# A new order of products, drains and exponentials in the rounds of a bidirectional gated delta rule scan

### Which function is being tuned?

```python
def gated_delta_rule_chunked(q, k, v, g, beta):
    ...
    lower = jnp.where(tri_strict, jnp.einsum("bhnid,bhnjd->bhnij", k_beta, k) * decay, 0.0)
    a_mat = jnp.eye(GDN_CHUNK) + lower
    sol = lax.linalg.triangular_solve(a_mat, rhs, left_side=True, lower=True, unit_diagonal=True)
    ...
    attn_intra = jnp.einsum("bhnid,bhnjd->bhnij", q, k) * decay

    def step(state, inp):
        u_i, w_i, q_i, k_i, a_i, gl = inp
        v_new = u_i - jnp.einsum("bhid,bhde->bhie", w_i, state)
        o_i = jnp.einsum("bhid,bhde->bhie", q_i, state) + jnp.einsum("bhij,bhje->bhie", a_i, v_new)
        state = state * gl[..., None, None] + jnp.einsum("bhid,bhie->bhde", k_i, v_new)
        return state, o_i
    ...
o_fwd = gated_delta_rule_chunked(q, k, v, g_f, beta_f)
o_bwd = flip(gated_delta_rule_chunked(flip(q), flip(k), flip(v), flip(g_b), flip(beta_b)))
```

### What does the change do?

The lists of all four engines are put in another order in the scan; the products, drains and exponentials are the same. On TensorE `carried_outputs` and `own_outputs` of the round before and the `scores` of the round ahead move to other places between `solve` and `forward`. On ScalarE both `decay` of round i + 2 come at the end of round i, and `row_decay` of round i + 1 behind the copy of `solve(i, 0)`. On GpSimd the products for decayed keys and for decayed queries alternate. On VectorE both `less_carried` come ahead of the first `second_drain`, and `collect` and `weighted` are placed to fit.

```diff
--- before.py
+++ after.py
@@ -115,11 +115,12 @@
 
         def behind(j, d):
             return [("o", j, 2 * d + x) for x in both] if j >= 0 else []
-        order += ([("kS", i, c, x) for c in both for x in both] if i > 0 else []) + behind(i - 1, 0)
+        order += [("kS", i, c, x) for c in both for x in both] if i > 0 else []
         order += pair("y", 0) + ([("kq", 0, d, x) for d in both for x in both] if i == 0 else [])
-        order += [("w", i, 1)] + pair("y", 1) + ahead(0, 0) + [("w", i, 2)] + ahead(0, 1)
-        order += pair("y", 2) + behind(i - 1, 1) + ([] if more else behind(i, 0)) + [("w", i, 3)] + pair("y", 3)
-        order += ahead(1, 0) + [("kv", i, d) for d in both] + ahead(1, 1) if more else behind(i, 1)
+        order += behind(i - 1, 0) + [("w", i, 1)] + pair("y", 1) + [("w", i, 2)]
+        order += ahead(0, 0) + pair("y", 2) + (ahead(0, 1) if more else behind(i, 0))
+        order += [("w", i, 3)] + behind(i - 1, 1) + pair("y", 3) + ahead(1, 0)
+        order += ([("kv", i, d) for d in both] + ahead(1, 1)) if more else behind(i, 1)
     return {key: n for n, key in enumerate(order)}
 
 
@@ -1728,27 +1729,27 @@
                 if i > 0:
                     for c in both:
                         carried(i, c)
-                    carried_outputs(i - 1, 0)
                 solve(i, 0)
                 if i == 0:
                     for d in both:
                         first_scores("kq", d)
                 else:
-                    own_outputs(i - 1, 0, 0)
+                    carried_outputs(i - 1, 0)
                 forward(i, 1)
                 if i > 0:
+                    own_outputs(i - 1, 0, 0)
+                solve(i, 1)
+                if i > 0:
                     own_outputs(i - 1, 0, 1)
-                solve(i, 1)
+                forward(i, 2)
                 scores(i + 1, 0, 0)
-                forward(i, 2)
+                solve(i, 2)
                 scores(i + 1, 0, 1)
-                solve(i, 2)
-                if i > 0:
-                    carried_outputs(i - 1, 1)
                 if not more:
                     carried_outputs(i, 0)
                 forward(i, 3)
                 if i > 0:
+                    carried_outputs(i - 1, 1)
                     own_outputs(i - 1, 1, 0)
                 solve(i, 3)
                 if i > 0:
@@ -2301,18 +2302,17 @@
                     b = wait_full(act, G_GDN, GDN_AT[("y", i, 0, s)])
                     rows = block_rows(0, s)
                     nc.scalar.copy(yv[i % 2][0][rows, :], ps[rows, b, :]).then_inc(drained[b], 1)
-                    if i + 1 < NT:
-                        step = s - 1 if i == 0 else s
-                        if step == 0:
-                            decay(i + 1, 0)
-                        if step == 1:
-                            row_decay(i + 1)
-                        if step == 2:
-                            decay(i + 1, 1)
+                    if s == (2 if i == 0 else 0) and i + 1 < NT:
+                        row_decay(i + 1)
+                    if i == 0 and s < 2:
+                        decay(1, s)
                     if i == NT - 1 and s != 2:
                         n = 2 * (s - s // 3)
                         out_squares(n, i - 3 + n // 2)
                         out_squares(n + 1, i - 3 + n // 2)
+                if i + 2 < NT:
+                    for d in range(2):
+                        decay(i + 2, d)
 
             root(6 * HEADS)
             out_squares(6, NT - 1, (0, 1))
@@ -2764,7 +2764,7 @@
                         wait_full(pool, G_GDN, GDN_AT[("o", i - 2, 2 * d + 1)])
                     G.memset(yv[i % 2][d], 0.0).then_inc(gdn_y0, 1)
 
-            def key_rows(i):
+            def decayed_queries(i):
                 for d in both:
                     pool.wait_ge(gdn_rexp, 2 * i + d + 1)
                     t = tile_of(d, i)
@@ -2772,13 +2772,9 @@
                         for c in both:
                             for x in both:
                                 wait_full(pool, G_GDN, GDN_AT[("kS", i - 1, c, x)])
-                    G.tensor_tensor(KdT[d], QdT[(i + 2) % 3][d], KTall[:, :, t * P:(t + 1) * P], ALU.mult).then_inc(gdn_keys, 1)
-
-            def decayed_queries(i):
-                for d in both:
-                    pool.wait_ge(gdn_rexp, 2 * i + d + 1)
-                    t = tile_of(d, i)
                     if i > 0:
+                        G.tensor_tensor(KdT[d], QdT[(i + 2) % 3][d], KTall[:, :, t * P:(t + 1) * P], ALU.mult
+                                        ).then_inc(gdn_keys, 1)
                         pool.wait_ge(gdn_keys, 2 * (i - 1) + d + 1)
                     G.tensor_tensor(QdT[(i + 2) % 3][d], QdT[(i + 2) % 3][d], QTall[:, :, t * P:(t + 1) * P], ALU.mult
                                     ).then_inc(gdn_qd, 1)
@@ -2812,7 +2808,6 @@
             decay_args(1)
             for i in range(NT):
                 if i + 1 < NT:
-                    key_rows(i + 1)
                     decayed_queries(i + 1)
                     clear(i + 1)
                 if i + 2 < NT:
@@ -3252,27 +3247,26 @@
                 more = i + 1 < NT
                 if i > 0:
                     less_carried(i, 0)
+                    less_carried(i, 1)
                 second_drain(i, 0)
-                if i > 0:
-                    less_carried(i, 1)
                 if i == 0:
                     for d in both:
                         for x in both:
                             first_weighted("kq", d, x)
+                less_forward(i, 1)
                 collect(i - 1, 0)
-                less_forward(i, 1)
+                second_drain(i, 1)
                 collect(i - 1, 1)
-                second_drain(i, 1)
                 if more:
                     state_decay(i, 0)
                 else:
                     head_sums(0)
+                less_forward(i, 2)
                 weighted(i + 1, 0, 0, 0)
-                less_forward(i, 2)
-                weighted(i + 1, 0, 0, 1)
                 if not more:
                     gated(0)
                 second_drain(i, 2)
+                weighted(i + 1, 0, 0, 1)
                 weighted(i + 1, 0, 1, 0)
                 if not more:
                     head_sums(1)
```

### Where does the old version spend its time?

How to read it: one execution, slowest core, us unless ns; L and a number is a source line. 1 busy time by engine, 2 the same in 40 slices (tenths; PEclk the granted TensorE clock), 3 DMA queues, 4 the chain that set the end, 5 groups by cost and what they waited for, 6 DMA issues and landing times. The chain is left out here.

```text
span 2665.5 us, 36604 instructions
## 1 busy us (share of the span) xinstructions
PE 2569.6 (96%) x14362; PEld 2036.4 (76%) x14362; DVE 1777.0 (67%) x2694; ACT 926.5 (35%) x1610; POOL 559.0 (21%) x277
## 2 busy tenths in 40 slices
PE   7999998999799999999999999999989999999998
PEld 5875557874488887788888888867987888887787
DVE  5894995752758668999683354333277666666987
ACT  4435354421445454333232212231143323232422
POOL 1312545620000004333211111234400000003330
PEclk9999998979899999999999999999999999999999
DMA  4011032340133336323221222252422222226231
GB/s 163 32 65 67 32 126 92 102 151 16 64 115 107 115 107 246 111 95 111 91 91 53 74 78 68 80 189 87 143 72 72 86 81 86 81 80 224 92 126 63
DMA packets 195337, 262.28 MB, mean 98 GB/s; under 512 B 16480, under 2 KB 122336, under 8 KB 194784
## 3 DMA queue, kind: packets, MB, share of 16 engines
q1 hardware_dynamic: 195168, 259.95, 29.1%
HBM read 196.80 MB, written 61.93 MB: 97 GB/s over the span
## 5 line engine op out<-in xcount | busy, mean ns | idle before, releaser
L1420 PE MATMUL ps<-gl_t,gl_slot 128*128 128x512 f32 x1056 | 244.6, 391 | 2.4 <-DVE gl_t L4075 2.4
L1428 PE MATMUL ps<-b_hi,a_hi 128*128 128x512 f32 x592 | 231.6, 391 | 9.6 <-DVE sb L3719 7.6
L1420 PEld LDWEIGHTS ps<-gl_t,gl_slot 128*128 128x128 f32 x1056 | 199.3, 189 | 44.5 <-DVE gl_t L4075 2.9
L2846 POOL TENSOR_TENSOR s_raw<-ff_raw 128x1024 f32<-128x1024 f32 x2 | 5.1, 2564 | 964.2 <-DMA ff_raw<-hid_rows 512.9
L3719 DVE TENSOR_TENSOR sb<-sb,ps 128x512 f32<-128x512 f32 x272 | 173.7, 681 | 33.2 <-PE ps L1428 33.1
L1420 PE MATMUL ps<-gl_b,gl_slot 128*128 128x512 f32 x768 | 181.9, 395 | 4.3 <-DVE gl_slot L4107 4.3
L1420 PE MATMUL ps<-ff_t,slot 128*128 128x512 f32 x768 | 179.4, 393 | 4.4 <-DVE ff_t L3373 4.4
L1420 PE MATMUL ps<-H_hi,tw_hi 128*128 128x512 f32 x448 | 175.6, 392 | 0.0
L1420 PE MATMUL ps<-H_rest,tw_hi 128*128 128x512 f32 x448 | 174.4, 389 | 0.0
L1420 PE MATMUL ps<-H_hi,tw_lo 128*128 128x512 f32 x448 | 174.3, 389 | 0.0
L1420 PEld LDWEIGHTS ps<-gl_b,gl_slot 128*128 128x128 f32 x768 | 146.3, 191 | 35.7 <-issue 2.6
(11 more groups left out here) (475 smaller groups left out, 5965.8 us busy)
## 6 DMA issues: line engine op xcount, KB each, us to landing
wraw<-in_w_ff SPq DMA_DIRECT2D x16, 1024.0 KB, 6.1
ff_raw<-ff_rows SPq DMA_DIRECT2D x8, 2048.0 KB, 8.0
slab_raw<-in_w_ff SPq DMA_DIRECT2D x16, 1024.0 KB, 5.1
ff_rows<-quad SPq DMA_DIRECT2D x61, 256.0 KB, 2.0
traw<-in_w_in SPq DMA_DIRECT2D x28, 512.0 KB, 4.3
wq_raw<-in_w_in SPq DMA_DIRECT2D x6, 2048.0 KB, 8.6
wraw<-in_w_gate SPq DMA_DIRECT2D x22, 512.0 KB, 4.0
wraw<-in_w_up SPq DMA_DIRECT2D x22, 512.0 KB, 5.3
```

What stands on the lines that cost most here:

```text
L1420: mm = nc.tensor.matmul(out_ap, stationary(a, k), moving(c, k), start=(k == 0 and n == 0), stop=(k == kts - 1 and n == 2))
L1428: mm = nc.tensor.matmul(out_ap, stationary(a, k), moving(c, k), start=(fresh and k == 0 and n == 0), stop=(k == 1 and n == 2), skip_group_ ...
L2846: G.tensor_tensor(s1, s3, a22, ALU.add).then_inc(dn_as, 1)
```

### What were the times without the change?

| what | us |
| --- | --- |
| median of 3 executions | 2667.32 (2664.99 to 2672.38) |
| profiled execution, its own time | 2667.32 |
| profiled execution, span | 2665.5 |
| TensorE busy in the span | 2569.6 (96%) |
| VectorE busy | 1777.0 (67%) |
| ScalarE busy | 926.5 (35%) |
| GpSimd busy | 559.0 (21%) |

### What happened to the run time?

Change in run time: +3.0%.

The kernel after takes 2743.95 us (2742.26 to 2745.81), the kernel before beside it 2666.15 us: a ratio of 1.0298, with a 95% interval of 1.0261 to 1.0335. That is slower, as forecast, but by 78 us in place of 27 us, and outside the range of 2682 to 2722 us. The profiled execution after took 2738.87 us, its span is 2737.1 us.

What follows compares the result with a forecast made beforehand. The prediction took TensorE to bound the scan. Losses of 3.9 us in each of rounds 1 to 6 (23.4 us), about 0.7 in round 7 and perhaps 2 in round 0 gave 2694 us, range 2682 to 2722.

Steps and rivals of the forecast that it cites:

- What bounds the stage: Eight-round scan: TensorE, busy 20.04 of 20.33 us a round, bounds it; a new order wins at most about 0.3 us a round.
- The chain through GpSimd and ScalarE: Scan round: VectorE done at 1.46 us, GpSimd at 3.98, ScalarE's exponentials about 6.5, then the copy; forward(1) at 7.5, not 4.64.
- the gap that opens ahead of solve(0): Scan round: one block less ahead of solve(0), which cannot start sooner than 2.23 us, so TensorE idles; 1.0 us.
- 3.9 us a round, 23.4 us in all: Scan rounds 1 to 6: 2.9 us for later forward(1) plus 1.0 us idle ahead of solve(0) lost each round.
- Idle stretches may also lower the clock ... a smaller part is likelier: Scan: idle TensorE may lose clock, as the last round's 0.71 grant suggested; not in the sum, only a lopsided range.
- bad case: Scan: if half of each round ran at half clock, the kernel's time would near 2740 us.
- Rounds 0 and 7: Scan ends: round 7, without exponentials ahead, loses about 0.7 us; round 0, copies waiting behind exponentials, perhaps 2 us.

### Why was the prediction wrong: the wait was sized rightly, the clock behind it was not?

**The main cause.** The new list of ScalarE puts the exponentials of the round after next ahead of the copy of solve(0), the first result of a round. The exponentials wait for GpSimd's argument, GpSimd waits for VectorE's last `weighted`, which reads the buffer that it writes, and TensorE stands idle for 3.2 us ahead of forward(1) (the product that takes what is solved first from the rows that follow) in rounds 2 to 6. Behind that wait TensorE's granted clock is at 0.50, half of full speed, and stays there for most of the round, so a round takes about 36 us on average in place of 20.1. With products that nothing reads put into TensorE's idle stretches, and ScalarE's copy as late as ever, rounds 2 to 6 ran at a clock of 1.00, a round took 24.2 us, and the kernel took 2689.32 us in place of 2743.95. So of the 78 us lost, about 25 are the waits and about 55 the clock. In the profiles rounds 2 to 6 by themselves lost 80.5 us, of which 20.6 us stayed when the clock was held and 60.0 us went.

**What bounds the stage: right.** TensorE was busy for 20.04 us of a round's 20.33 us before, and the new order had almost nothing to win. The other engines' busy times are the same before and after.

**The chain through GpSimd and ScalarE: right to a tenth of a microsecond in rounds 2 to 6.** The prediction put the start of forward(1) at 7.5 us after the round's first product, in place of 4.64. The trace has 7.57 us. The prediction added 1.0 us for the gap that opens ahead of solve(0); the trace shows it as 1.02 us. Round 1, which was priced like the others, missed: there the arguments and exponentials of both directions stand ahead of the copy, 4.64 us on GpSimd and 4.79 us on ScalarE, forward(1) starts 11.3 us into the round behind 8.02 us of idle time, and the round lost 6.8 us in place of 3.9 us.

**3.9 us a round, 23.4 us in all: right for the waits of rounds 2 to 6.** That sum needs the clock to hold. In the run in which added products held it, a round of 2 to 6 took 24.2 us, just what the prediction's terms give (20.33 + 3.9). That this kernel was slower by 24.6 us as a whole, so near the forecast, is in part chance: in its profile round 0 was 2.1 us longer than before, round 1 0.8 us shorter and the last stretch of the scan 1.9 us shorter, each at another clock than before.

**"Idle stretches may also lower the clock ... a smaller part is likelier": this step failed.** The prediction saw the hazard, in the last round of the kernel before, which ran at a clock of 0.71, but put it at nothing in its sum, called a smaller part likelier without a reason, and cut the range at 2722 us. In fact the clock fell in every one of rounds 2 to 6. In one of them forward(1) starts at 533.14 us and the next round at 563.29: 30.15 us for products that take 16.73 us at full clock. That is 13.4 us lost in this round, more than three times the wait that set it off. The prediction's bad case, half of a round at half clock and a time near 2740 us, came close in time, in part by luck: in four of the five rounds some 30 of 38 us ran at half clock, and round 0 and the last stretch of the scan gave 13.3 us back.

The trace of the kernel before had a nearer warning in its round 0, where a block of 32 products keeps its 1.08 us behind 1.50 us of idle time and takes 1.92 us behind 2.52 us, less than the 3.2 us that the prediction itself forecast:

```profile
402.80 1.08 PE L1665 MATMUL ps<-sb 32*32 32x64 f32 x32 [1.50 <-DVE sb L3196]
...
409.62 1.92 PE L1665 MATMUL ps<-sb 32*32 32x64 f32 x32 [2.52 <-DVE sb L3196]
```

The Trainium skill, page "TensorE: Matmul & The Clock Gate", section "HAM oscillation — how this bites in real kernels", tells of a loop in which each tile starts at the lower clock because of the wait before it, and pays for that anew every time. The trace agrees: the solve block of 32 products took 1.08 us ahead of the wait and 1.92 us behind it, in each of rounds 2 to 6.

**Rounds 0 and 7: wrong in sign, and small beside the rest.** They were to lose 2 us and 0.7 us. Round 0 became 3.4 us shorter: TensorE was idle in it for 5.0 us in place of 5.9 us, and its clock was 0.92 in place of 0.79. The last stretch of the scan, from the first product of round 7 to the next stage, became 9.9 us shorter, because it ran at 1.00 where it had run at 0.63. The order alone does not give these gains: in the run with both idle stretches filled, which has the order of the kernel after and no added products in rounds 0 and 7, these two stretches took 26.66 us (clock 0.68) and 30.87 us (clock 0.72) in place of 21.15 and 22.90 us.

**Which part of the change does it.** With ScalarE's list put back alone, the kernel took 2678.82 us; with ScalarE's list changed alone, 2703.62 us, against 2664.77 us for the kernel before beside them. So the parts cost 14 and 39 us by themselves, and 78 us together. Most of the difference goes with how long the clock stays low: about 9 us of a round when ScalarE's list alone was changed, about 30 us in four of the five rounds of the whole change. Filling the added 1.0 us of idle time ahead of solve(0) did not take it away: with that stretch alone filled the kernel still took 2742.0 us (2732 and 2752 us in two executions), while with the long one alone filled it took 2690.73 us. Why the clock comes back later in the new order was not settled; in the run with only the short stretch filled rounds of 29 to 30 us and of 38 us stood side by side in the same order of products.

### What carries over to other kernels?

In an engine's list, work that waits for other engines should not stand ahead of a short copy that the bounding engine waits for; follow its releases back through every engine before moving it. Where TensorE bounds a stage at full clock, price a wait of a few microseconds twice, as idle time and as the products behind it at half clock; here the second price was 13.4 us in most rounds, against 3.9 us for the first. To tell the two apart, fill the idle time with products that nothing reads, and leave the wait as it is.

### What did the runs show of the hardware that was not expected?

With an idle stretch of 3.1 to 3.2 us in each of rounds 2 to 6, and TensorE otherwise busy but for at most 1.02 us, the clock was halved in every one of these rounds, and it came back only after some 9 to 30 us of products with almost no idle time between them. It can also come back sooner: in round 0 of the kernel after, behind 2.73 us of idle time, the forward products that start at 406.10 ran at half clock, and the solve block at 409.61 took 1.08 us again. In the run with the new order and ScalarE's list put back, with no idle stretch longer than 1.01 us in the round, the clock still fell in one of rounds 2 to 6 (25.73 us at 0.80, beside rounds of 21.1 to 21.4 us at 1.00), and that kernel's time spread from 2670 to 2690 us. In the new order the clock came back in either of two places of the same round, 8 us apart in the round's length: in the first block of `scores` behind forward(1) or the solve right after it, or only in the fourth block of `scores`, at the round's end.

The Trainium skill, page "TensorE: Matmul & The Clock Gate", section "What's actually happening", names the two levels, 1.2 and 2.4 GHz. The trace agrees with two levels: the block of 32 small products took 1.08 us at a clock of 1.00 and 1.92 us at 0.50, and was seen in between only where the clock changed within the block.
